# One transfer of the memory instead of two, at another place, and what that moves in the ring of weight slabs

### Which function is being tuned?

```python
h = rms_norm(x, ln_mix[layer])
x = x + hybrid_mixer(h, cos, sin, w_in[layer], ..., w_out[layer])
h = rms_norm(x, ln_cross[layer])
m = rms_norm(mem, ln_mem[layer])
x = x + cross_attention(h, m, w_cross_q[layer], w_cross_kv[layer], w_cross_o[layer])
h = rms_norm(x, ln_mlp[layer])
x = x + squared_relu_mlp(h, w_mlp_up[layer], w_mlp_down[layer])
return rms_norm(x, ln_final)
```

### What was edited?

The memory gets a place over the retention's and GLA's buffers, 8 KB behind `RET_AT`, where ring slots 5 and 6 were. It is loaded by one DMA of 2 MiB, which ACT issues in the round of narrow slab 29 (`w == SLABS - 2`), behind its part of stick-breaking head 1 and a wait for all GLA heads; `x_own` follows at once. The old issues go, and `mem_in` is awaited at 16 instead of 32.

Five ring slots get other homes. Slots 5 and 6 lie over narrow buffers and are loaded once slabs 28 and 29 are multiplied; slot 7 lies over tiles 4 to 7 of `kv` and waits until stick-breaking head 1 is done; slot 8 lies over the narrow buffer of slab 30; slots 9 to 11 lie where 10 to 12 were; slot 12 lies over tiles 8 to 11 of `kv` and waits until all heads are done.

DVE's low part of ring slab 1 moves from in front of the last eviction into the last stick-breaking head.

```diff
                   26: [("heads_done", H_RET + NH + 1)] * 3,
-                  30: [("heads_done", H_GLA + NH + 1)] * 2 + [("slab_mul", NARROW_AT[n] + 1) for n in (28, 29)]}
+                  30: [("slab_mul", NARROW_AT[28] + 1), ("slab_mul", NARROW_AT[29] + 1), ("heads_done", H_SB + 3)]}
     RING_AT = [*(OWN_RAW_AT + 8192 * (SLOT[w] - NARROW_RAW) for w in OWN_AT[-2:]), DEAD_AT, DEAD_AT + 8192,
-               *(RET_AT + 8192 * j for j in range(3)), *(RAW_AT + 8192 * (n % NARROW_RAW) for n in (28, 29, 30)),
-               *(RAW_AT - 8192 * j for j in (3, 2, 1))]
+               RET_AT, *(RAW_AT + 8192 * (n % NARROW_RAW) for n in (28, 29)), KV_AT + 8192,
+               RAW_AT + 8192 * (30 % NARROW_RAW), *(RAW_AT - 8192 * j for j in (3, 2, 1)), KV_AT + 2 * 8192]
...
-        mem_n = at(KV_AT + 8192, "mem_n", [P, MT, D])
+        mem_n = at(RET_AT + 8192, "mem_n", [P, MT, D])
...
+                    if g == RING - 1:
+                        sp.wait_ge(on["heads_done"], 4 * NH + 1)
                     if g >= RING:
                         sp.wait_ge(on["wide_used"], g - RING + 1)
...
             def memory_norm():
-                act.wait_ge(on["mem_in"], 32)
+                act.wait_ge(on["mem_in"], 16)
...
                 if w == SLABS - 2:
                     act.wait_ge(on["heads_done"], H_GLA + NH + 1)
+                    act.dma_start(mem_n[:], mem.rearrange("(a p) d -> p a d", p=P)).then_inc(on["mem_in"], 16)
+                    act.dma_start(x_t[:], kview(x_cols)[:, :, OWN]).then_inc(on["own_in"], 16)
...
                 if w == SLABS - 1:
                     act.wait_ge(on["slab_mul"], NARROW_AT[-2] + 1)
                     wide_hi(1)
-                    act.wait_ge(on["heads_done"], H_SB + 3)
-                    act.dma_start(mem_n[:, 0], mem[0:P]).then_inc(on["mem_in"], 16)
-                    act.dma_start(x_t[:], kview(x_cols)[:, :, OWN]).then_inc(on["own_in"], 16)
             run_segment(stick(NH - 1))

             act.wait_ge(on["heads_done"], 4 * NH + 1)
-            act.dma_start(mem_n[:, 1], mem[P:2 * P]).then_inc(on["mem_in"], 16)
...
                 chain.link(ts(sb_m[:], sb_x[:], -1.0, 0.0, ALU.mult, ALU.min))
+                if hd == NH - 1:
+                    wide_lo(1)
                 dve.wait_ge(on["sb_l"], hd + 1)
...
-                if w == SLABS - 1:
-                    wide_lo(1)
-
```

### What does the profiler show before the change?

The page is one execution under the profiler, slowest core; times in us unless marked ns, Lnnn a source line. Parts: engine busy times, 40 slices in busy tenths (PEclk is TensorE's granted clock), DMA queues, the critical chain, the costliest instruction groups (busy, mean ns, idle before and its releaser), DMA issues.

```text
span 1259.7 us, 15673 instructions; the slowest of 8 cores (1235.2 to 1259.7 us)
## 1 busy us (share of the span) xinstructions
PE 1110.5 (88%) x6574; PEld 875.7 (70%) x6574; DVE 810.4 (64%) x853; ACT 637.1 (51%) x657; POOL 41.0 (3%) x118
## 2 busy tenths in 40 slices
PE   5899999999999999998198899988988887876776
PEld 3788888888888888886176698765766664544445
DVE  4686456364533354334279775888889887877777
ACT  5532222223213332334378775777777766666665
POOL 7000000000002000000000000000000000000000
PEclk9799999999999999999588898999989989899999
DMA  8454233133332234237597993899999999999995
GB/s 254 168 171 152 80 134 135 69 134 107 114 116 101 104 131 166 83 119 224 193 333 240 337 372 120 266 350 347 331 346 341 337 336 345 337 341 337 345 348 213
DMA packets 45256, 285.83 MB, mean 227 GB/s; under 512 B 8945, under 2 KB 8961, under 8 KB 11138
## 3 DMA queue, kind: packets, MB, share of 16 engines
q1 hardware_dynamic: 42496, 282.17, 64.6%
q10 hardware_dynamic: 2690, 2.67, 0.7%
HBM read 284.29 MB, written 0.52 MB: 226 GB/s over the span
## 4 chain that ended last, share of the span: by engine, by line
PE 56%; DMA 19%; DVE 18%; ACT 5%; issue 1%; SPq 0%; DVEq 0%; ACTq 0%
DVE ring L1991 15%; DMA ring_raw<-in_w_mlp_down_dram 13%; PE slab_ps L608 9%; PE slab_ps L610 8%; PE slab_ps L609 8%; PE slab_ps L640 6%; PE mix_ps L1005 3%; ACT ring_hi L1389 3%; DMA mem_n<-in_mem_dram 2%; DMA ring_raw<-in_w_mlp_up_dram 2%; PE slab_ps L1015 2%; PE mix_ps L1002 2%; PE mix_ps L1015 2%; PE slab_ps L1005 2%; DMA x_all<-in_x_dram 1%
## 5 line engine op out<-in xcount | busy, mean ns | idle before, releaser
L1991 DVE TENSOR_TENSOR ring<-ring_raw,ring_hi 128x2048 fp32r<-128x2048 f32 x207 | 466.0, 2288 | 79.1 <-ACT ring_hi L1389 78.7
L1389 ACT ACTIVATE ring_hi<-ring_raw 128x2048 fp32r<-128x2048 f32 (+1 forms) x209 | 394.7, 1906 | 101.4 <-DMA ring_raw<-in_w_mlp_down_dram 59.1
L608 PE MATMUL slab_ps<-act,w_hi 128*128 128x512 f32 (+1 forms) x496 | 212.6, 429 | 13.0 <-DVE act L1605 13.0
L610 PE MATMUL slab_ps<-act,w_lo 128*128 128x512 f32 (+1 forms) x496 | 196.3, 396 | 0.0
L609 PE MATMUL slab_ps<-act,w_hi 128*128 128x512 f32 (+1 forms) x496 | 195.8, 395 | 0.0
L1005 PE MATMUL mix_ps<-ring,st 128*128 128x512 f32 x400 | 125.0, 425 | 11.6 <-DVE ring L1991 9.1
L1002 PE MATMUL mix_ps<-ring_hi,st 128*128 128x512 f32 x400 | 121.0, 415 | 10.1 <-ACT ring_hi L1389 5.1
L608 PEld LDWEIGHTS slab_ps<-act,w_hi 128*128 128x128 f32 (+1 forms) x496 | 93.6, 189 | 35.8 <-issue 18.3
L610 PEld LDWEIGHTS slab_ps<-act,w_lo 128*128 128x128 f32 (+1 forms) x496 | 93.2, 188 | 22.5 <-issue 0.6
L1005 PEld LDWEIGHTS mix_ps<-ring,st 128*128 128x128 f32 x400 | 75.7, 199 | 47.0 <-DVE ring L1991 32.3
L609 PEld LDWEIGHTS slab_ps<-act,w_hi 128*128 128x128 f32 (+1 forms) x496 | 93.9, 189 | 16.0 <-issue 1.6
(11 more groups left out here) (397 smaller groups left out, 1302.9 us busy)
## 6 DMA issues: line engine op xcount, KB each, us to landing
ring_raw<-in_w_mlp_up_dram SPq DMA_DIRECT2D x64, 1024.0 KB, 23.6
ring_raw<-in_w_mlp_down_dram SPq DMA_DIRECT2D x64, 1024.0 KB, 33.0
w_raw<-in_w_first_dram SPq DMA_DIRECT2D x30, 1024.0 KB, 5.5
own_raw<-in_w_first_dram SPq DMA_DIRECT2D x26, 1024.0 KB, 5.5
ring_raw<-in_w_mix_out_dram SPq DMA_DIRECT2D x16, 1024.0 KB, 12.9
ring_raw<-in_w_cross_q_dram SPq DMA_DIRECT2D x16, 1024.0 KB, 8.1
ring_raw<-in_w_key_t_dram SPq DMA_DIRECT2D x16, 1024.0 KB, 13.1
ring_raw<-in_w_value_dram SPq DMA_DIRECT2D x16, 1024.0 KB, 8.2
```

The source lines that it names most:

```text
L608: mm(ps, wh, xh, start=first, stop=False)
L610: return mm(ps, wl, xh, start=False, stop=last)
L1389: fn(ring_hi[g % HI][:, lo:up], ring_raw[g % RING][:, lo:up], ACT.Copy).then_inc(on["wide_hi"], 1)
L1991: tt(ring[g % RING][:], ring_raw[g % RING][:], f32(ring_hi[g % HI][:]), ALU.subtract).then_inc(on["wide_lo"], 1)
```

### How long did it take before?

| what | us |
|---|---|
| median of 3 runs (1261.7 to 1266.51) | 1261.84 |
| the profiled execution's own time | 1261.63 |
| its span, on the slowest core (core 1) | 1259.7 |
| spans of all cores | 1235.2 to 1259.7 |
| PE busy | 1110.5 |
| DVE busy | 810.4 |
| ACT busy | 637.1 |

### What was predicted before the run?

Bounds: ACT's wait for the memory, then from about 790 us DMA at 340 GB/s. Core 1: 1259.7 - 23.0 - 1.6 - 1.0 + 3.7 = 1237.8; slowest core 1238 to 1239, hence 1240 us; own range 1233 to 1246, widened 1232 to 1250.

### What happened to the run time?

Change in run time: -1.3%.

On the first chip the changed kernel takes 1249.18 us (median; the single runs 1243.23, 1247.9, 1250.47 and 1264.58), the kernel before 1263.15: a ratio of 0.987, interval 0.9845 to 0.9891. The kernel is faster, and inside the forecast range of 1232 to 1250, but 9 us over the forecast of 1240 (8 without that run). It is also over the 1246 up to which the sum itself went. Three more series, on three different chips, gave 0.983 (0.980 to 0.986), 0.991 (0.9895 to 0.9925) and 0.982 (0.981 to 0.984). I call the chips of the four series A, B, C and D. On D the changed kernel takes 1240.5 us. So the main question of what follows is what costs some 9 us on A and C and not on D.

What follows compares the result with a forecast made beforehand.

Steps and rivals of the forecast that it cites:

- the sum: Spans less the gains plus the loss at the end: cores 1, 2 and 6 at 1237.8, 1239.0 and 1237.8 us.
- The stall goes, and its cause: ACT's wait for the memory's second half, behind x_own's small packets, goes: 23.0 us on core 1, 19.3 on core 2.
- A race which core 6 came out of better: Who issues first around 574 us decides how long the memory's wait takes; core 6 waited only 9.0 us.
- The low part: Moving DVE's work on ring slab 1 ends the last stick-breaking head 1.6 us earlier (bounds 0.4 and 2.3).
- Other homes and SP's order: New ring slots and waits on SP before the attention don't let the DMA engines run dry: cost 0.
- The lead of the loads: In the refill, slab 31 lands at 653 and is split at about 671.6: 18 us ahead, so nothing is lost.
- rival of the half-eaten gain: Without a stall to refill the ring in, splits catch up with loads up to slab 31: 1251 us, chance 0.06.
- What the end loses: Late cores lose the 410 GB/s bonus at the tail's end when both cores come together: 3.7 us (bounds 0 and 3.7).
- rival of a slower tail: After the attention, cores in step load slabs slower, 3.30 us each instead of 3.08: 1272 us, chance 0.03.
- The clock: TensorE regains part of its clock lost after the stall, from 617 to 632 us: 1 us gained (bounds 0 and 2).
- The upper extreme for core 2: Core 2's span with the least gains, full loss at the end and 0.8 us for the issues: 1241.8 us.

Runs made afterwards that it cites:

- x_own alone moved: The kernel before with only x_own's load moved earlier, behind the second stick-breaking head: 1261.3 us, 0.991 of the kernel before on chip B.
- x_own late: The kernel before with x_own's load moved behind the last head, directly ahead of the memory's second half: 1268.5 us, 0.996 of the kernel before.

### Why the prediction held, and where it did not

- *The stall goes, and its cause.* Right on every core. That x_own's place on the queue makes the long part of the stall is shown by x_own alone moved; that the early issue is not needed, by the loads issued 16 us later. "A race which core 6 came out of better" was right but not seen through: it is one between two cores of a pair, and every pair has a winner.
- *The low part:* 2.0 us instead of 1.6, inside the bounds; the last eviction comes 2.5 us earlier after that same slab issue, and the mask takes 0.24. The Trainium skill (GPSIMD Engine Reference, "Key points"), that GpSimd contends with VectorE's two-input instructions, agrees with 0.24 us against 1.29 when one instruction was moved there and back. The two splits behind the last y_out came another 0.4 earlier (4.34 us after it instead of 4.73), since the issue that stood between is gone; that was not in the sum.
- *Other homes and SP's order:* costs nothing, though not quite as argued. SP issued two ring slabs beside the memory, 6 and 7, not one, so the memory landed at 570.4 on core 1 instead of 568 and x_own at 576.7 instead of 575, and only four slabs are left for the time from 574. Slab 11 lands at 591.8 there and slab 12 is issued at 587.4, as worked out. On core 5 of A, whose last head is late, the DMA engines did run dry, with 29 GB/s from 593 to 597. The lead of the loads absorbs it: over slabs 8 to 60 no slab lands less than 11.9 us ahead of its split, on any core of the four traces; the least is that of slab 31, 12 to 15 us instead of the 18 worked out. The rival of the half-eaten gain did not come.
- *What the end loses:* the term was 3.7 us for the late cores and none for core 6. From the issue of slab 61 to the last landing it takes 458.9 us instead of 455.6 on A (means of eight cores), 457.6 instead of 454.7 on D, and 461.3 instead of 456.4 on C: 3.4, 2.9 and 4.9 us, on C more than the upper bound. The early cores lose it as well, as they had their bonus at the start of the tail, where they loaded alone. Core 0 of before and of the changed kernel on A, some 20 us into it:

```profile
792.00:800.00 8.00, 7.70 (x31) 5.02 (x30) 8.00 (x5) 6.86 (x5) 0.00 (x0) 1.00 1.01 419
```

```profile
788.00:796.00 8.00, 7.66 (x30) 5.07 (x29) 8.00 (x5) 7.16 (x4) 0.00 (x0) 1.00 1.02 332
```

  The estimate by the Trainium skill (HBM Reference, "Specifications (TRN2)") was 3.4 us; the bonus and the race go by pairs of cores here, as two cores to a domain would have it. The tail itself stays at 340 GB/s, so the rival of a slower tail falls.
- *The clock:* the step that failed. I took 1 us, with bounds of 0 and 2, from the end of the long stretch at 1.2 GHz alone. From the memory's first square to slab 16 the four late cores of A gain 1.2 to 3.5 us. Over the whole way from that square to the issue of slab 61 the mean of the eight cores falls from 170.0 to 166.8 us on D, more than the upper bound. On A it goes from 170.6 to 171.2 and on C from 171.0 to 176.3: there the spells at 0.81 take the gain back, and on C five us more, where the bounds had no room for a loss.
- *The 9 us of A:* the traced execution there was 3 us over the forecast, and its slowest core, 5, is a late one. The two others, at 1247.9 and 1250.5, were not traced; that they are like those of C, with the spells, is an inference from their time.
- *The range:* A's median lies in it only through the part from 1246 to 1250, which was kept for a gain that the ring eats. That did not come, so there the hit is luck. The upper extreme for core 2 also adds up to 1242.0 and not 1241.8, which does not change the range.
- *The sum* comes out on D (1240.5 against 1240), but partly by luck, with two terms off that cancel: the cores on time end at 1227 to 1234, better than the 1238 forecast, and the slowest, at 1239.0, is a late one. That the metric takes the slowest of eight cores, each with its own dips of the clock, was in the sum only as far as core 2 was late in the one execution I had.

### What carries over to other kernels?

A transfer of many small pieces, put in a queue ahead of one that is waited for, holds it for as long as its pieces take to go one for one with the other queue's large ones, or until that queue runs dry. Put it behind, and even 16 us less of lead do no harm to the one that matters. When a stall goes, ask what it covered: here it hid late cores, gave each core of a pair its neighbour's bandwidth for a while, and kept the cores of a pair apart. A gain that rests on the granted clock is to be timed on more than one chip before a difference of half a per cent is believed.

### What was not expected of the hardware?

- A granted clock of 0.81, in spells of 3 to 119 us, most of them at the same times on both cores of a pair; 286 instead of 331 matmuls in 50 us go with it. The Trainium skill (TensorE: Matmul & The Clock Gate, "Seeing it yourself") states a third rate beside half and full, 13/16 or 81.2%, as a peak-current limit that takes a whole die. The value agrees with the 0.81 here; the reach does not, since on C one pair of a die had 141 to 144 us of it between 630 and 800 us and the other none.
- A DMA issue that held its engine for 10.42 us, directly behind x_own's 2048 small packets; behind the memory's 256 packets of 8 KB x_own's issue takes 0.48. Small packets ahead are not enough: in the kernel before, 1129 of x_own's still stood ahead of the second half when core 1 issued it, and that issue took 0.35 us. With x_own late, ACT came free on the eight cores when 1612 to 1778 of them were left. How many may stand there, and why, is not shown further.
- The two cores of a pair settle at 340 GB/s each, and one alone moves 410 to 419: somewhat less than the 358 and 425 that the prediction cites.
